# The second residual gate's last two weight chunks and their sum, moved from the last attention heads to the pause of the second norm

## What was changed

The chunks `row` 6 and 7 stand behind `wo` in the order of loads, no longer in heads 6 and 7. Their strips are multiplied in the second norm's pause, into bank 2, with two filler matmuls behind them in place of four. ScalarE copies them out behind the norm's reciprocal root. The sum over the partitions follows the turning of the normed tokens, in place of one filler matmul, and VectorE adds the bias behind the first group's hidden product. The banks of `hidden_turn` are exchanged, since bank 2 is taken until then.

```diff
@@ -62,11 +62,12 @@
 CHUNKS += [("q", j) for j in range(2)] + [("own", j) for j in range(3 * NB)]
 for _h in range(HEADS):
     CHUNKS += [("gate", 2 * _h), ("gate", 2 * _h + 1)]
-    if _h >= 4:
+    if _h in (4, 5):
         CHUNKS += [("row", _h)]
     if _h == 3:
         CHUNKS += [("branch", 0), ("branch", 1)]
-CHUNKS += [("branch", j) for j in range(2, 8)] + [("wo", j) for j in range(4)] + [("fi", 0), ("fi", 1)]
+CHUNKS += [("branch", j) for j in range(2, 8)] + [("wo", j) for j in range(4)]
+CHUNKS += [("row", 6), ("row", 7), ("fi", 0), ("fi", 1)]
 for _i in range(1, FG):
     CHUNKS += [("fi", 2 * _i), ("fi", 2 * _i + 1), ("fo", _i - 1)]
 CHUNKS += [("fo", FG - 1)]
@@ -955,7 +956,7 @@
                     pe.wait_ge(s_csl, 1)
                 if kh == 0:
                     pe.wait_ge(s_rtaken, g)
-                strips(bank(7), place, kh).then_inc(s_used, 1)
+                strips(bank(STRIP_BANK[g]), place, kh).then_inc(s_used, 1)
 
             def gate_row_sum(g):
 
@@ -968,7 +969,7 @@
                 else:
                     pe.wait_ge(s_rcp, g - 1)
                 part = macc[4 + g] if g < 2 else lrow2[g % 2]
-                mmul(bank(7), ones, part[:, :], start=True, stop=True).then_inc(s_rsum, 1)
+                mmul(bank(STRIP_BANK[g]), ones, part[:, :], start=True, stop=True).then_inc(s_rsum, 1)
 
             def inverse():
                 pe.wait_ge(s_hy, 1)
@@ -1006,7 +1007,7 @@
                 turn_weights(h)
                 if h == 0:
                     inverse()
-                if h >= 4:
+                if h in (4, 5):
                     gate_strips(h)
             values(HEADS - 1)
 
@@ -1025,7 +1026,6 @@
                     group3(bank(n % 4), z_hi[b], z_lo[b], "branch", n, NB).then_inc(s_used, 1)
 
             pe.wait_ge(s_zlop, 1)
-            gate_row_sum(3)
             branch(Z_A)
             pe.wait_ge(s_ao, HEADS)
             pe.wait_ge(s_pta, HEADS)
@@ -1056,14 +1056,16 @@
                     mm.then_inc(s_used, 1)
 
 
-            keep_running(2, 4)
+            gate_strips(6)
+            gate_strips(7)
+            keep_running(1, 2)
             pe.wait_ge(s_x1n, 1)
             for c in range(KT):
                 mm = turn(bank(H2_BANK[c])[:, c % 4 * P:(c % 4 + 1) * P], x1n[:, c * P:(c + 1) * P])
                 if c in (1, 3, 7):
                     mm.then_inc(s_h2tr, 1)
 
-            keep_running(2, 1)
+            gate_row_sum(3)
 
             def hidden(i, kh):
                 if kh == 0 and i >= 2:
@@ -1077,8 +1079,10 @@
                 pe.wait_ge(s_gh, i + 1)
                 if i >= 2:
                     pe.wait_ge(s_gTlo, i - 1)
+                if i == 1:
+                    pe.wait_ge(s_rtaken, 4)
                 for j in range(2):
-                    mm = turn(bank(2 + i % 2)[:, j * P:(j + 1) * P], gh[:, i % 2, j * P:(j + 1) * P])
+                    mm = turn(bank(3 - i % 2)[:, j * P:(j + 1) * P], gh[:, i % 2, j * P:(j + 1) * P])
                 mm.then_inc(s_gtr, 1)
 
             def ffn_out(i):
@@ -1127,7 +1131,7 @@
             def strips_out(g):
 
                 act.wait_ge(s_used, rank(WHERE["row", 2 * g + 1], read_by_pe))
-                copy(lrow2[g % 2][:, :], bank(7)).then_inc(s_rcp, 1)
+                copy(lrow2[g % 2][:, :], bank(STRIP_BANK[g])).then_inc(s_rcp, 1)
 
             def row_out(g):
                 act.wait_ge(s_used, 2 * g + 2)
@@ -1272,8 +1276,8 @@
                 if h == 0:
                     act.wait_ge(s_utr, NBLK)
                     act.dma_start(modr[:, :, :], gbias).then_inc(s_gb, 16)
-                if h in (5, 7):
-                    strips_out(h // 2)
+                if h == 5:
+                    strips_out(2)
                 if h == 3:
                     act.wait_ge(s_rsum, 1)
                     act.dma_start(xo_t[:, :], xown).then_inc(s_xown, 16)
@@ -1318,6 +1322,7 @@
                 func(mrg[:, t], x1[:, t], ACT.Square, accum_out=rs[:, 3 * half:3 * half + 1]).then_inc(s_ss2, 1)
             act.wait_ge(s_v2, 2)
             func(rs[:, 2:3], rs[:, 1:2], ACT.Abs_reciprocal_sqrt).then_inc(s_r2, 1)
+            strips_out(3)
             for k in (0, 1, 4, 5, 6, 7):
                 act.wait_ge(s_h2tr, 3 if k >= 4 else 1)
                 func(h2T[:, k, :], bank(H2_BANK[k])[:, k % 4 * P:(k % 4 + 1) * P], ACT.Identity,
@@ -1328,7 +1333,7 @@
                 act.wait_ge(s_gtr, i + 1)
                 if i >= 2:
                     act.wait_ge(s_used, rank(WHERE["fo", i - 2], read_by_pe))
-                copy(gT_hi[:, i % 2, :, :], bank(2 + i % 2, width=256)).then_inc(s_gT, 1)
+                copy(gT_hi[:, i % 2, :, :], bank(3 - i % 2, width=256)).then_inc(s_gT, 1)
 
             for i in range(FG):
                 if 0 < i < FG - 1:
@@ -1703,7 +1708,7 @@
                 dve.wait_ge(s_rsum, g + 1)
                 if g == 0:
                     dve.wait_ge(s_gb, 16)
-                tt(modr[:, g, :], bank(7), modr[:, g, :], ALU.add).then_inc(s_rtaken, 1)
+                tt(modr[:, g, :], bank(STRIP_BANK[g]), modr[:, g, :], ALU.add).then_inc(s_rtaken, 1)
 
             for h in range(HEADS):
                 s = h % 2
@@ -1780,7 +1785,6 @@
                     tt(mrg[:, t], mrg[:, t], ytmp[:, t], ALU.add).then_inc(s_yev, 1)
                     dve.wait_ge(s_yev, n + 1)
                 if n == 0:
-                    gate_row(3)
                     chunk_lo("branch", 4)
                 if n == 1:
                     dve.wait_ge(s_zna, 1)
@@ -1832,7 +1836,7 @@
 
             def turned_lo(i):
                 dve.wait_ge(s_gT, i + 1)
-                tt(gT_lo[:, i % 2, :, :], bank(2 + i % 2, width=256).rearrange("p (j t) -> p j t", j=2),
+                tt(gT_lo[:, i % 2, :, :], bank(3 - i % 2, width=256).rearrange("p (j t) -> p j t", j=2),
                    gT_hi[:, i % 2, :, :].bitcast(F32), ALU.subtract).then_inc(s_gTlo, 1)
 
             for i in range(FG):
@@ -1845,6 +1849,8 @@
                 if i >= 2:
                     dve.wait_ge(s_gtr, i - 1)
                 tt(gh[:, i % 2, :], sg[:, i % 2, :], bank(i % 2)[:, 256:512], ALU.mult).then_inc(s_gh, 1)
+                if i == 0:
+                    gate_row(3)
                 if i < FG - 1:
                     chunk_lo("fo", i)
             turned_lo(FG - 1)
@@ -1859,6 +1865,7 @@
 
 
 
+STRIP_BANK = (7, 7, 7, 2)
 ROW_SUM_AT = {2: 0, 3: 1, 6: 2}
 H2_BANK = (6, 6, 7, 7, 3, 3, 3, 3)
 KD_BANK = (0, 2, 4, 4, 6, 6, 6, 6, 6)
```

## The program it belongs to

```python
mx = (jax.nn.silu(c) @ w_mod[l] + b_mod[l])[:, None, :]
sh1, sc1, g1, sh2, sc2, g2 = jnp.split(mx, 6, axis=-1)
hx = modulate(rmsnorm(x, g_norm1[l]), sh1, sc1)
px = hx @ w_in[l]
...
attn_x = na_latent(q, k, v, kc, vc, rpb[l])
x_mix = run_mixer(px, attn_x, make_filt(x.shape[1]))   # four branches, gated, summed, @ w_o
...
x = x + g1 * x_mix
x = x + g2 * swiglu(modulate(rmsnorm(x, g_norm2[l]), sh2, sc2), w_ffn_in[l], w_ffn_out[l])
```

## Where the time went without the edit

| | before |
|---|---|
| median of 3 runs | 569.51 us (568.7 to 657.28) |
| the profiled execution: its time, its span | 567.17 us, 564.4 us |
| spans of the 8 cores | 562.6 to 564.4 us |
| PE busy | 539.9 us (96%) |
| DVE busy | 415.6 us (74%) |
| ACT busy | 215.0 us (38%) |
| DMA moved | 125.78 MB, mean 223 GB/s |
| the heads' last values matmul starts | 416.65 us |
| the second norm's pause on TensorE | 457.89 to 462.21 us |

### One profiled run, no edit

The page is one execution under the profiler, slowest core; times in us unless marked ns, Lnnn a source line. Parts: engine busy times, 40 slices in busy tenths (PEclk is TensorE's granted clock), DMA queues, the critical chain, the costliest instruction groups (busy, mean ns, idle before and its releaser), DMA issues.

```text
span 564.4 us, 6460 instructions; the slowest of 8 cores (562.6 to 564.4 us)
## 1 busy us (share of the span) xinstructions
PE 539.9 (96%) x2466; PEld 386.1 (68%) x2466; DVE 415.6 (74%) x645; ACT 215.0 (38%) x253; POOL 90.9 (16%) x67
## 2 busy tenths in 40 slices
PE   2999999999999999989999999999999889999996
PEld 1334667768888878859878755555568657888885
DVE  3289668677979999723699889942239989889884
ACT  5657432210000020043110144434367577777762
POOL 0000043322333534000000100072080000000000
PEclk9999999999999999999999999999999999999999
DMA  7997911332535210498783599678779999999940
GB/s 223 334 334 259 263 82 75 114 110 75 182 125 215 75 45 31 125 300 268 275 279 143 165 326 349 237 264 258 266 239 299 344 343 346 340 344 333 332 163 37
DMA packets 21406, 125.78 MB, mean 223 GB/s; under 512 B 2176, under 2 KB 4352, under 8 KB 7680
## 3 DMA queue, kind: packets, MB, share of 16 engines
q1 hardware_dynamic: 19648, 120.62, 63.4%
q10 hardware_dynamic: 1728, 4.76, 2.6%
HBM read 124.85 MB, written 0.52 MB: 222 GB/s over the span
## 4 chain that ended last, share of the span: by engine, by line
PE 77%; DVE 16%; ACT 3%; DMA 2%; issue 1%; SPq 0%; DVEq 0%; ACTq 0%
PE ps L739 13%; PE ps L741 13%; PE ps L740 13%; PE ps L831 10%; PE ps L878 8%; DVE kspec L1571 4%; DVE raw_lo L1761 4%; PE ps L610 3%; PE ps L920 2%; PE ps L632 2%; PE ps L946 2%; PE ps L640 2%; DMA xr<-in_xc 2%; DVE macc L1505 1%; DVE cfo L1677 1%
## 5 line engine op out<-in xcount | busy, mean ns | idle before, releaser
L1761 DVE TENSOR_TENSOR raw_lo<-raw,raw_hi 128x2048 fp32r<-128x2048 f32 x41 | 93.6, 2290 | 9.1 <-ACT raw_hi L1110 8.0
L1110 ACT ACTIVATE raw_hi<-raw 128x2048 fp32r<-128x2048 f32 x41 | 78.5, 1915 | 15.0 <-PE ps L741 15.0
L831 PE MATMUL ps<-raw,ho 128*128 128x512 f32 x144 | 65.5, 598 | 0.0
L739 PE MATMUL ps<-h_hi,whi 128*128 128x512 f32 x128 | 52.5, 410 | 0.7 <-DVE h_lo L1430 0.5
L741 PE MATMUL ps<-h_hi,wlo 128*128 128x512 f32 x128 | 50.0, 391 | 0.0
L740 PE MATMUL ps<-h_lo,whi 128*128 128x512 f32 x128 | 49.8, 389 | 0.0
L878 PEld LDWEIGHTS ps<-ho,raw 128*128 128x128 f32 x384 | 47.0, 190 | 3.8 <-issue 3.8
L831 PEld LDWEIGHTS ps<-raw,ho 128*128 128x128 f32 x144 | 26.1, 190 | 33.1 <-issue 31.7
L878 PE MATMUL ps<-ho,raw 128*128 128x130 f32 (+1 forms) x384 | 47.4, 282 | 0.0
L739 PE MATMUL ps<-whi,h_hi 128*128 128x512 f32 x112 | 43.9, 392 | 0.3 <-ACT kraw L1110 0.3
L741 PE MATMUL ps<-whi,h_lo 128*128 128x512 f32 x112 | 43.6, 389 | 0.0
(11 more groups left out here) (256 smaller groups left out, 980.9 us busy)
## 6 DMA issues: line engine op xcount, KB each, us to landing
raw<-in_w SPq DMA_DIRECT2D x98, 1024.0 KB, 11.4
mod_w<-in_w SPq DMA_DIRECT2D x8, 1024.0 KB, 20.6
xr<-in_xc SPq DMA_DIRECT2D x8, 512.0 KB, 13.2
a_b<-in_bias ACTq DMA_DIRECT2D x8, 320.0 KB, 9.7
raw<-in_w SPq DMA_DIRECT2D x2, 512.0 KB, 12.7
xr<-in_xc SPq DMA_DIRECT2D x1, 1024.0 KB, 11.9
modr<-in_gbias ACTq DMA_DIRECT2D x1, 1024.0 KB, 13.9
w_sb<-in_w SPq DMA_DIRECT2D x1, 768.0 KB, 14.8
```

The lines of the kernel that those rows point to most:

```text
L739: mmul(o, a_hi, b_hi, start=start, stop=False)
L831: mm = mmul(o, x[:, k0 + k, :], place[:, k * width:(k + 1) * width], start=start and k == 0, stop=stop and k == n - 1)
L1110: return nc.scalar.activation(o, i, f, **kw)
L1761: tt(raw_lo[SLOT[WHERE[kind, i]]][:, :], place[:, :], hi_place(kind, i)[:, :].bitcast(F32), ALU.subtract).then_inc(s_lod, 1)
```

## Measured

New time over old: 1.0022, so close to no change.

| | before | after |
|---|---|---|
| median, of 20 runs each | 567.96 us (from 567.41) | 569.32 us (from 567.84) |
| ratio, 95% interval | | 1.0022 [1.0013, 1.003] |
| spans of the 8 cores in the profiled execution | 562.6 to 564.4 us | 561.3 to 567.5 us |

The kernel became 0.22% slower, some 1.25 us, where 1.5 us faster was forecast. Some executions fall into a slower state of the chip (maxima of 657.28 us before and 626.89 us after); the ratio leaves them out.

The account below looks back on a forecast made before the run. It took gapless TensorE to bound the end of the heads and VectorE's halvings the first FFN group: 2.2 us saved less 0.7 is 1.5 faster, with hardly a wait for loads; 568.0 us, range 565.9 to 570.2.

Parts of the forecast that it names:

- later landings but hardly a wait: Loads moved into the stretch where the DMA is full: chunks land later, but almost nothing waits for them.
- the 21 us between the last landing and the end of the kernel: Last transfer in the kernel before ended near 542, 21 us ahead of the end; taken as room for later loads.
- 6 us of transfer less 2 of earlier start: Two chunks of 1.05 MB at some 342 GB/s take 6 us; about 2 come back by the earlier start.
- strongest way to the other side: Last FFN groups: chunks land 6 us later, spare time is used up, FFN waits about 3 us for DMA; 571.1 us.
- The heads: End of the heads on TensorE: head 6's strips save 1.0 us, head 7's 0.25, the sum 0.9; branches 2.2 earlier.
- The pause: Second norm's pause: 2.0 us of strips and 1.8 of fillers replace 3.59 of fillers, sum replaces last filler; no cost.
- The addition in the FFN: First FFN group: VectorE's bias add returns among halvings running end to end while TensorE waits behind them; plus 0.7 us.

## Looking back

### Why the prediction was wrong

The prediction was 568.0 us and 1.5 us faster; the change was 1.25 us slower. That 569.32 us still lies between the 565.9 and 570.2 given owes to the width of that range, and to a start from 569.51 us (3 runs) where 20 runs gave 567.96. The direction failed at one step: that the two moved loads would cause "later landings but hardly a wait".

**The main cause.** The change takes two chunks of 1.05 MB out of a stretch in which the DMA had room and puts them into a stretch, from the load of `branch` 6 to the last FFN chunk, in which it has none (share 0.99 to 1.00 from 430 to 540 us). The FFN's first three chunks, `fi` 0 to `fi` 2, land 4 to 5 us later (`fi` 2 at 454.7 against 449.9, mean of the cores), and ScalarE rounds them ahead of the norm's squares in its order. So on the core where it came last the norm's result (`x1n`) began at 463.2 us in place of 461.4, though its input was ready earlier. Three runs show that it is the loads. With only one of the two chunks issued 14 us earlier, into the time in which the DMA stood idle, and all bytes and all arithmetic kept, the kernel took 0.9966 [0.9952, 0.9979] of the time before, where the change took 1.0022 [1.0013, 1.003]. With the two chunks cut to a quarter and the same number of instructions it took 0.9995 [0.9982, 1.0008]. With the rounding of `fi` 2 moved behind the norm the latest norm came 2.6 us earlier (460.6 against 463.2), and the time stayed at 1.0018 [1.0008, 1.0028], since ScalarE then waited for the DMA in the FFN, on the core that ended last for 10.6 us in all. The same move in the kernel before changed nothing (0.9999 [0.999, 1.0008]).

**Where the reasoning on the loads slipped.** It took as slack the 21 us between the last landing and the end of the kernel. That is no slack: the last chunk has yet to be rounded, subtracted and multiplied, and so has every other. Slack is the distance of each chunk from its landing to its first reader. For `fi` 2 that was 454.5 less 449.9, 4.6 us on average, and 3.8 on core 0, where it landed at 451.6 and its rounding began at 455.43. The need was the later landing, 4.8, and the 2.2 us by which the reader wanted it earlier. Seven does not go into 4.6, and the 2.4 left over eat the 2.2 gained. The size of the delay itself was forecast nearly right: 6 us of transfer less 2 of earlier start makes 4, and 4.2 to 5.0 were measured for `fi` 0 to `fi` 2; the earlier start was 1.7, by the landing of `branch` 6. The prediction's strongest way to the other side named the late chunks, but in the last FFN groups, at 3 us and as unlikely. The first readers were the norm's neighbours. That way was not empty, though: the slack (here from landing to rounding, mean of the cores) falls from group to group, in the kernel before from 11.5 us at `fi` 4 to 5.0 at `fi` 20, and the change left 1.0 of that. There too 4.8 of later landing and the forecast gain of 1.5 come to more than 5.0, so by this estimate the last groups would have taken 1.3 us, most of the gain, had the norm not taken it first; with the rounding of `fi` 2 out of the norm's way they did.

**The heads.** 2.2 us were forecast (1.0, 0.25 and 0.9) and 2.2 of a head start of 2.8 are the change's: right. It is the branches' first product that shows it, 419.40 against 422.21, less the 0.58 that core 0 was ahead before the strips of head 6. By the norm it had become worthless on the late cores, for the reason above.

**The pause.** Fillers and strips in the same hole were forecast as free. That held for the strips and the sum, and missed a follower: with the norm late and fewer fillers TensorE idled for 4.69 us on the slowest core, and its clock was at 1.2 GHz for a part of what followed. It fell on four of eight cores and cost some 0.6 us on two of them. With six fillers in place of two the clock stayed full on all cores, and the kernel was no faster (1.0039 [1.0026, 1.0051]), so this is not the main cause.

**The addition in the FFN.** The bias addition was forecast to cost 0.7 us in the first FFN group. It takes 0.69, and from the norm's result to the end the cores with no lasting loss by the clock took 103.6 to 103.8 us against 103.0 to 103.4: right, or high by 0.2.

**The metric.** The sum was made on one core. The gain is in the trace: one core ended at 561.3 us, 3.1 less than the slowest before. But the time is that of the slowest of eight, and loads differ between cores. As long as each load came some us ahead of its reader, that difference hid: in the kernel before `fi` 2 already landed between 447.6 and 451.6 us on the eight cores. Once the slack was spent, it went into the spans, 6.2 us from first to last in place of 1.8 (5.2 in place of 2.7 in the mean of all executions with recorded spans).

### What to carry to other kernels

When a load is moved, ask two things of the stretch where it lands in the order: is the DMA full there, and how long before its first reader does each chunk behind it land, on the core where it lands last? The second is read from the start of the reader against the landing, not from the end of the last transfer. Look also for the place where the issuing queue waits for memory, since the DMA is idle behind such a wait (a share of 0.01 for 6 us on core 5 of the kernel after); a load that can go ahead of it cost nothing here, provided that a slot is free and can be spared until the load is read. With both chunks loaded in heads 6 and 7 as before, and their slots held until the pause, the slots were not to be spared: the kernel took 1.0075 [1.0063, 1.0087] of the time before.

### What the runs showed of the hardware beyond what was expected

- Neighbouring cores got their loads at different times. With the two loads cut to a quarter, ScalarE began to round `fi` 2 at 454.87 and 452.09 us on cores 0 and 1, 452.71 and 455.93 on 2 and 3, 455.35 and 452.33 on 4 and 5, 456.39 and 452.26 on 6 and 7: one early and one late in each pair. In the kernel after the pairs 2 and 3, 4 and 5, 6 and 7 were 3.2 to 5.5 us apart. Each time it is the core that was already ahead, by its own span, when it copied head 6's turned weights that gets `fi` 2 earlier: in all 32 pairs of the eight traces, and in 27 of them by more than it was ahead (in those three pairs 1.3, 1.8 and 2.9 us ahead became 3.2, 3.9 and 5.5). That the two share a memory is stated by the Trainium skill, "HBM Reference", "Specifications (TRN2)"; why the lead grows, and what gives a core its first lead, no run here shows.
- Over a short stretch a core can be well above its long mean: core 6 of the kernel after moved 400 GB/s from 417 to 423 us, right after the idle stretch, and core 4 moved 415, where 333 to 347 are seen in a continuous stream. Their neighbours, cores 7 and 5, moved 146 and 216 in the same stretch of their own spans.
